# Reordering side work between two layers of an encoder: pooling-weight scaling on another engine, one copy earlier, one subtraction later

## What was changed

It does four things. The product of the pooling weights with their scales moves from VectorE's program to GpSimd's. ScalarE copies the mixed features of tile 2 (`mx2`) right after those of tiles 0 and 1, ahead of the square root of tile 0, with a one-element square root in between; before, it copied them after that root. VectorE no longer waits for bank `mx2` before it adds to tile 1. The subtraction from the slot positions moves from the middle of the last turns to their end, ahead of the final `add_sums`.

```diff
@@ GpSimd, layer 1
                     gp.dma_start(x[CACHE_ROW:CACHE_ROW + 15, 2, :], a["cache_pool"][0]).then_inc(s["pool_c_in"], 16)
+                    gp.wait_ge(s["pool_in"], 16 * 3)
+                    for k in range(2):
+                        gp.tensor_tensor(pool_w[:, :, k, :], pool_w[:, :, k, :], pool_s.rearrange("p (g n) -> p g n", g=4), ALU.mult)\
+                          .then_inc(s["pool_scaled"], 1)
                     gp.wait_ge(x_ready, 6)
@@ ScalarE
                 if l:
                     for g in range(4):
                         copy(xt[:, 2 * g:2 * g + 2, 0:2 * P], ("mx", g), lambda ps: ps[:, :].rearrange("p (k n) -> p k n", k=2))
+                    copy(xt[:, :, 2 * P:T_COLS], ("mx2",), lambda ps: ps[:, :].rearrange("p (k n) -> p k n", k=8))
...
-                if not l:
+                if l:
+                    warm(ACT.Sqrt)
+                else:
                     act.wait_ge(stored, 16 * MIX_STORES)
                 ln_sqrt(2 * l, 0)
-                if l:
-                    copy(xt[:, :, 2 * P:T_COLS], ("mx2",), lambda ps: ps[:, :].rearrange("p (k n) -> p k n", k=8))
                 copy_xt(l + 1, (0, 1))
@@ VectorE, expert turns
-                    if last and m == QUAD:
-                        dve.wait_ge(s["pick_ready"], r * GROUPS + GROUPS + 1)
-                        dve.tensor_scalar(pos_x[:, :, :], pos_x[:, :, :], -float(SLOTS), None, ALU.add).then_inc(s["next_round"], 1)
-                        dve.wait_ge(s["next_round"], r + 1)
...
                 turns(r, GROUPS // 2 - 1, True)
+                dve.tensor_scalar(pos_x[:, :, :], pos_x[:, :, :], -float(SLOTS), None, ALU.add).then_inc(s["next_round"], 1)
+                dve.wait_ge(s["next_round"], r + 1)
             add_sums(PAIRS * rounds, END_SUM_BANKS, True)
@@ VectorE, layer 1
                     def add_pooled(t, rows):
-                        if t == 1:
-                            banks.full(dve, ("mx2",))
                         if t == 2:
                             dve.wait_ge(stored, 16 * (MIX_STORES + 2))
...
-                    dve.wait_ge(s["pool_in"], 16 * 3)
-                    for k in range(2):
-                        dve.tensor_tensor(pool_w[:, :, k, :], pool_w[:, :, k, :], pool_s.rearrange("p (g n) -> p g n", g=4), ALU.mult)\
-                           .then_inc(s["pool_scaled"], 1)
                     layer_norm(2, add_pooled)
```

## The program it belongs to

```python
def layer_norm(x, g, b):
    mu = jnp.mean(xf, axis=-1, keepdims=True)
    var = jnp.mean(jnp.square(xf - mu), axis=-1, keepdims=True)
    return ((xf - mu) * lax.rsqrt(var + LN_EPS) * g + b)
...
def pool_mixer(x, past, pool_w, pool_scale):
    ...
    for g, w in enumerate(POOL_WINDOWS):
        sl = slice(g * POOL_GROUP, (g + 1) * POOL_GROUP)
        ...
        mean = (cs[:, idx + 1, sl] - cs[:, lo, sl]) / cnt[None, :, None]
        mix = (mean - x[..., sl]).astype(x.dtype)
        outs.append(mix @ pool_w[g])
    y = jnp.concatenate(outs, axis=-1) * pool_scale
...
for layer in range(DEPTH):
    out = hybrid_mixer(x, ...) if layer % 2 == 0 else pool_mixer(x, pool_past, pool_w, pool_scale)
    x = layer_norm(ALPHA * x + out, ln_g[layer, 0], ln_b[layer, 0])
    ffn = moe_layer(x, ...)
    x = layer_norm(ALPHA * x + ffn, ln_g[layer, 1], ln_b[layer, 1])
```

## The kernel as it stood

| what | value |
| --- | --- |
| median of 3 runs | 1395.76 us (1393.63 to 1396.01) |
| the profiled execution, its time | 1395.76 us |
| the profiled execution, its span | 1394.0 us |
| TensorE busy | 1334.0 us (96%) |
| VectorE busy | 607.7 us (44%) |
| ScalarE busy | 343.2 us (25%) |
| GpSimd busy | 46.2 us (3%) |
| chain that ended last | TensorE 93%, VectorE 3%, ScalarE 2% |
| mean granted TensorE clock | 0.981 |

### Its profile

How to read it: one execution, slowest core, us unless ns; L and a number is a source line. 1 busy time by engine, 2 the same in 40 slices (tenths; PEclk the granted TensorE clock), 3 DMA queues, 4 the chain that set the end, 5 groups by cost and what they waited for, 6 DMA issues and landing times.

```text
span 1394.0 us, 17816 instructions
## 1 busy us (share of the span) xinstructions
PE 1334.0 (96%) x6542; PEld 690.8 (50%) x6542; DVE 607.7 (44%) x1187; ACT 343.2 (25%) x689; POOL 46.2 (3%) x93
## 2 busy tenths in 40 slices
PE   6988989999999999999999789999999999999995
PEld 4566546555444444554444665444444554444442
DVE  0766356334343343434334774333334343333446
ACT  1633321222222222222212331222222222221213
POOL 6100101000000000000000100000000000000000
PEclk9998999999999999999999989999999999999998
DMA  9411028599989999998999724999899989998991
GB/s 280 120 48 77 16 90 333 199 386 388 385 366 409 383 376 376 392 387 345 421 389 403 267 91 154 366 388 391 341 414 383 390 359 411 388 388 357 398 398 53
DMA packets 72116, 435.71 MB, mean 313 GB/s; under 512 B 12915, under 2 KB 15075, under 8 KB 22016
## 3 DMA queue, kind: packets, MB, share of 16 engines
q1 hardware_dynamic: 69248, 428.13, 77.5%
q0 software_dynamic: 2816, 6.87, 1.6%
HBM read 433.23 MB, written 1.76 MB: 312 GB/s over the span
## 4 chain that ended last, share of the span: by engine, by line
PE 93%; DVE 3%; ACT 2%; issue 1%; DMA 1%; SPq 0%; DVEq 0%
PE bank L895 32%; PE bank L816 19%; PE bank L850 16%; PE bank L844 13%; PE bank L800 3%; PE bank L1232 2%; PE bank L905 1%; PE bank L1020 1%; PE bank L983 1%; DMA sb_x<-in_x_sample_dram 1%; PE bank L1011 0%; PE bank L1188 0%; DVE sb_ln_st L1706 0%; ACT sb_xt L1415 0%; DVE sb_x L1714 0%
## 5 line engine op out<-in xcount | busy, mean ns | idle before, releaser
L1629 DVE TENSOR_TENSOR sb_x<-sb_x,bank 128x512 f32<-128x512 f32 (+1 forms) x396 | 242.1, 679 | 103.1 <-PE bank L844 102.7
L850 PE MATMUL bank<-sb_wslot,sb_ht 128*64 128x512 f32 x1024 | 231.0, 593 | 0.0
L895 PE MATMUL bank<-sb_wslot,sb_xg_own 128*64 128x512 f32 x1024 | 226.5, 595 | 1.8 <-ACT sb_xg_own L1363 1.8
L895 PE MATMUL bank<-sb_wslot,sb_xt 128*64 128x512 f32 x1024 | 226.8, 595 | 0.0
L1652 DVE TENSOR_TENSOR sb_hh<-sb_sg,bank 128x256 f32<-128x256 f32 x64 | 27.0, 421 | 374.3 <-ACT sb_sg L1385 374.3
L1635 DVE SCALAR_TENSOR_TENSOR sb_yl<-bank,sb_gslot,sb_yh 128x512 fp32r<-128x512 f32 x128 | 96.1, 751 | 161.4 <-ACT sb_yh L1369 161.4
L1385 ACT ACTIVATE sb_sg<-bank 128x256 f32<-128x256 f32 x64 | 24.6, 384 | 552.3 <-PE bank L895 552.3
L844 PE MATMUL bank<-sb_yh,sb_place 128*128 128x512 f32 x396 | 159.4, 402 | 0.0
L844 PE MATMUL bank<-sb_yl,sb_place 128*128 128x512 f32 x396 | 156.6, 395 | 0.0
L850 PEld LDWEIGHTS bank<-sb_wslot,sb_ht 128*64 128x64 f32 x1024 | 72.8, 137 | 144.6 <-issue 140.6
L816 PE MATMUL bank<-sb_pick,sb_xh 128*128 128x512 f32 x384 | 142.9, 401 | 0.0
(11 more groups left out here) (311 smaller groups left out, 1040.8 us busy)
## 6 DMA issues: line engine op xcount, KB each, us to landing
sb_wslot<-in_moe_w_gate_dram SPq DMA_DIRECT2D x64, 2048.0 KB, 8.7
sb_wslot<-in_moe_w_up_dram SPq DMA_DIRECT2D x64, 2048.0 KB, 13.6
sb_wslot<-in_moe_w_down_dram SPq DMA_DIRECT2D x64, 2048.0 KB, 16.0
sb_w_in_hi<-in_w_in_dram SPq DMA_DIRECT2D x2, 2048.0 KB, 14.4
sb_w_in_lo<-in_w_out_dram SPq DMA_DIRECT2D x1, 4096.0 KB, 13.5
sb_w_in_lo<-in_w_in_dram SPq DMA_DIRECT2D x2, 1024.0 KB, 10.7
sb_ln_g<-in_ln_g_dram POOLq DMA_DIRECT2D x4, 512.0 KB, 4.8
sb_ln_b<-in_ln_b_dram POOLq DMA_DIRECT2D x4, 512.0 KB, 5.7
```

What stands on the lines that cost most here:

```text
L850: last = pe.matmul(y_b[c][64 * e:64 * e + 64, :], ht[:, k, 64 * e:64 * e + 64], w_down[u][:, e, k * D + c * 512:k * D + (c + 1) * 512], st ...
L895: last = pe.matmul(gu_b[64 * e:64 * e + 64, :], xgt[b][:, k, sl], w_gu[u][:, :, e, k * FE:(k + 1) * FE], start=k == 0, stop=k == DK_SLICES ...
L1629: dve.tensor_tensor(dst, dst, banks.tile[order[f]][0:rows, :], ALU.add).then_inc(s["added"], 1)
```

## On the chip

The edit cost 0.63% of the run time.

The changed kernel took 1403.2 us (median of 7 runs, 1398.82 to 1406.38), against 1394.32 us (7 runs, 1393.28 to 1396.33) for the kernel before, measured anew beside it. The ratio is 1.0063, with a 95% interval of 1.0053 to 1.0074: slower by about 8.8 us (7.4 to 10.3).

The account below looks back on a forecast made before the run. In the turn to layer 1 TensorE bounds until the last tile's mixed features at 800.40 us, then VectorE. Terms: 2.1 + 0.6 - 0.3 = +2.4 us, about 1398.2; predicted 1398.3 us, range 1396.3 to 1400.4.

Parts of the forecast that it names:

- the second term: Turn to layer 1: scaling the pooling weights leaves VectorE, 2.36 us just before a wait; at most 0.3 us gained.
- Disturbance of VectorE: Turn to layer 1: GpSimd might disturb VectorE's norms or delay the gains it loads next; one to two microseconds on top.
- The first term: Turn to layer 1: copying the last tile's features before the first square root delays VectorE's additions to tile 1; +2.1 us.
- the rival: Tile 0's delayed root hides behind TensorE's last pooling products and transposes; near 1395.9 us; chance of within 0.2%: 0.53.
- nothing behind it has slack: Turn to layer 1, behind VectorE's delayed additions to tile 1: the +2.1 us delay was taken to pass on whole.
- The third term: End of each layer: the 0.27 us subtraction moves from idle time to just ahead of six final additions; +0.3 us each.

## Afterwards

### Why the prediction was wrong

The forecast was 1398.3 us with at most 1400.4; measured were 1403.2 us, a ratio of 1.0063 (1.0053 to 1.0074) to the kernel before. The direction of its sum was right (+2.4 us), but it lies far short of the loss of about 8.8 us, and over half of its chance, 0.53, stood on a time within 0.2%.

**The main cause is that GpSimd's product of the pooling weights ran beside VectorE's norms and slowed them.** Two norm operations took 3.27 and 3.26 us instead of 1.29 and 1.28, both while GpSimd worked, with TensorE waiting for the result of each. Each ended 1.1 us after the one of GpSimd's two instructions that ran beside it, as if the engines took turns. With the scaling alone moved to GpSimd, the kernel took a ratio of 1.0037 (1.0023 to 1.0051) to the one before; with it alone put back on VectorE, the changed kernel fell from 1.0063 to 1.0018 (1.0009 to 1.0027), and the two operations took 1.29 and 1.28 us again. With GpSimd's product held back until the norms had ended, they took 1.28 us too, and GpSimd needed 4.67 us instead of 5.64. The traces agree in size: between layer 0's first final addition and layer 1's first expert product the changed kernel took 5.93 us more than the kernel before, with the scaling put back 0.41, and with the scaling alone moved 5.59.

The step of the prediction that failed is the second term: the move was booked as a gain of up to 0.3 us, since VectorE lost 2.36 us of work and GpSimd had some nine microseconds for it. It looked at whether GpSimd would be done in time. It was, at 784.60 us in the changed kernel, over seven microseconds ahead of the product that needs it. Disturbance of VectorE was named as a risk of one to two microseconds and kept out of the sum; it was +1.98 us on each of two operations, of which 0.8 us disappeared in TensorE's work on the tile before: +3.15 us at the first pooling product. The gain of 0.3 us didn't appear at all: TensorE idles 1.0 us ahead of its first pooling product before and after, for ScalarE's last copy, so the scaling on VectorE had not set it.

The Trainium skill has both halves of this on the page GPSIMD Engine Reference. Its section Key points says that GpSimd shares its SBUF interfaces with VectorE, with contention, among others, for VectorE instructions with two SBUF inputs. By that rule the trace agrees, since the stretched operations read the tokens and the norm's gain or bias from SBUF, 3.27 us beside 1.29. Not every one was stretched by every GpSimd instruction: beside a one-input multiplication one such operation took 1.28 us and two took 1.94. The same page of the Trainium skill, in its section Performance versus the Vector engine, gives 4497 ns for a two-input addition over 2048 columns; halved, that is an estimate of 2.25 us for 1024, and the product here took about 2.36 us for each half with VectorE idle.

The first term, the early copy, was right in mechanism and a little small at VectorE: +2.1 us were forecast. VectorE did wait for the first square root until the last tile's features were copied, 4.30 us, and the norm's second product then stood ahead of the additions to tile 1, +2.58 us, less the wait of 0.21 us that went, as forecast. The difference is some 0.25 us, most of it the one-element square root of 0.19 us between the copy and the real root, which the sum had left out. With the copy alone moved, the ratio was 1.0022 (1.0013 to 1.0031), about +3 us, so the rival by which this delay would be hidden behind TensorE's work didn't come true; but that nothing behind it has slack isn't shown either, as in that kernel's trace only 1.30 us of the 2.58 reached layer 1's first expert product.

The third term, the subtraction ahead of the final additions, was forecast at 0.3 us in each layer for its own length. The six additions start 0.58 us later: 0.26 us of work and 0.31 us of waiting for it. Moved alone it measured a ratio of 1.0007 (0.9997 to 1.0016), so that its cost in time isn't settled; at the end of layer 1 the traces show about 0.5 us.

The forecast also priced delays by their own length alone and left the clock out. With the scaling alone on GpSimd, a wait of 2.73 us was followed by 32 matmuls in 6.71 us at a granted clock of 0.50, the lower of TensorE's two levels, where in the changed kernel the same 32 took 3.84. In the changed kernel itself the clock added nothing up to the first pooling product (48 matmuls in 7.43 us, before 7.38), but it was low for longer later in the stage. From 44 to 56 us after the first final addition, in the kernel before and then in the changed one (stretch, us, busy time and instructions of PE, PEld, DVE, ACT, POOL, granted clock, DMA share, GB/s):

```profile
816.99:820.99 4.00, 4.00 (x10) 2.82 (x10) 2.70 (x6) 3.35 (x3) 0.00 (x0) 0.50 0.19 71
820.99:824.99 4.00, 4.00 (x13) 2.71 (x13) 3.55 (x14) 0.64 (x2) 0.00 (x0) 0.79 0.01 4
824.99:828.99 4.00, 4.00 (x17) 2.90 (x16) 3.30 (x16) 0.00 (x0) 0.00 (x0) 1.00 0.00 0
```

```profile
816.20:820.20 4.00, 3.31 (x22) 2.07 (x20) 3.97 (x3) 2.81 (x3) 1.05 (x2) 0.50 1.00 420
820.20:824.20 4.00, 3.41 (x22) 2.81 (x19) 1.13 (x1) 0.93 (x3) 0.00 (x0) 0.50 0.54 205
824.20:828.20 4.00, 4.00 (x12) 2.67 (x11) 3.63 (x11) 3.11 (x2) 0.00 (x0) 0.68 0.00 0
```

The full clock is back for good after 52 us before and after 56 us in the changed kernel. How much of the loss this carries no run separates. The three parts, each measured alone, make 0.37% + 0.22% + 0.07% = 0.66%, which agrees with the 0.63% of the whole, though each part is uncertain by 0.09 to 0.14%. What stays open is the rest between the +7.0 us that the trace of the changed kernel shows and the 8.8 us of the measured loss; its profiled execution was one of the shorter ones, and no longer one was traced.

### What to carry to other kernels

Before work moves from VectorE to GpSimd, look at what VectorE does in the time in which GpSimd will run, not only at whether GpSimd finishes in time: two-input operations on SBUF took 2.5 times as long beside a two-input product, each ending only after the GpSimd instruction beside it. Moving 2.36 us of work out of a place where the next wait belonged to another engine gained nothing. An earlier copy in an engine's order delays everything behind it until its source is there: ask when its input is ready, not only how long it takes, and count the delay at the engine that waits for what now stands behind it.

### What the runs showed of the hardware that was not expected

- GpSimd's two-input product and VectorE's two-input operations held each other up: 1.29 to 3.27 us on VectorE, 4.67 to 5.64 and 5.86 us on GpSimd. All four stretched operations of the two traced kernels with the overlap (the changed one, and the one with the scaling alone on GpSimd) end 1.07 to 1.09 us after the GpSimd instruction beside them, which looks like turns of whole instructions and not like a shared rate.
- A multiplication of the same tile by a constant took GpSimd longer, 7.10 us for two passes over 128x1024 beside VectorE's norms, than the product of two inputs did (5.64 and 5.86 us beside them, 4.67 alone), while VectorE's operations grew by at most 0.66 us. One of those began and ended inside GpSimd's first pass (781.35 to 783.29 us, the pass 780.34 to 783.95), so turns of whole instructions don't fit there. No run tells why.
- An idle time of TensorE doesn't fix what the clock takes behind it. After 7.12 us of idling, 48 matmuls took 8.11 us, and after 6.56 us they took 7.38; but in the kernel that scales behind the norms they took 8.30 us after the same 6.56, and in the changed kernel 7.43 after 9.12 and a second wait of 1.14. After a wait of 2.73 us in the midst of them, the last 32 took 6.71 us.
